# The SSD skip term moved from diagonal matmuls to GpSimd and VectorE, with other staging tiles and another order of filling units

## What was changed

The diagonal matmuls and their matrix go. GpSimd multiplies the chunk's `xs_tm` by the skip weight into a new f32 tile `xsD`, behind its product for the state, and VectorE adds `xsD` to `ybuf` ahead of the product with the gate (so `yb` is counted three times a chunk). The tiles in which the pieces M0 to M4 wait for their store are others (R, LT and qT hold none any more; xr and the two xl do), with the waits moved accordingly. The lists of filling units are in another order, `sp_rel` is called one unit later, and the normalisation of the conformer's convolution (`dve_cn`) runs ahead of the unit pt4 and not at the end of its stage.

```diff
 FILL_S = [
     [["o0"], ["o1"], ["q0"], ["o2"], ["o3"], ["q1"]],
-    [["o4"], ["o5"], ["q2"], ["o6"], ["o7"], ["yt0", "q3"]],
-    [["cg0"], ["ca0"], ["cg1", "ca1"], ["cg2"], ["ca2"], ["yt1", "cg3", "ca3"]],
+    [["o4"], ["o5"], ["q2"], ["cg0"], ["ca0"], ["yt0", "q3", "cg1"]],
+    [["o6"], ["o7"], ["ca1", "cg2"], ["ca2"], ["cg3"], ["yt1", "ca3"]],
...
 FILL_A = [
...
-    ["x9", "pv1", "x10", "c7", "z1", "c8", "pt4", "c9", "z2", "lr0", "pt5"],
-    ["x11", "pv2", "c10", "z3", "z4", "c11", "ct0", "ct1", "pt6", "z5", "ct2", "pt7", "ct3", "z6", "z7", "pv3"],
+    ["x9", "pv1", "z1", "c7", "z2", "c8", "pt4", "c9", "pt5", "lr0", "z3", "z4"],
+    ["x10", "pv2", "x11", "c10", "z5", "c11", "pt6", "ct0", "ct1", "z6", "pt7", "ct2", "ct3", "z7", "pv3"],
...
-        self.Mst = [self.R[:, 0, :], self.R[:, 1, :], V(self.gza, [[1, 2048]]), V(self.gzc, [[1, 2048]]),
-                    self.LT, V(self.qT, [[1, 2048]]), V(self.h01, [[1, 2048]]), V(self.Pm, [[1, 2048]]), V(self.cin, [[1, 2048]])]
+        xr, xl = self.xr_all.bitcast(BF16), [x.bitcast(BF16) for x in self.xl]
+        self.Mst = [V(self.gza, [[1, 2048]]), V(self.gzc, [[1, 2048]]), V(self.cin, [[1, 2048]]), V(xr, [[1, 2048]]),
+                    V(xr, [[1, 2048]], 2048), V(self.Pm, [[1, 2048]]), V(self.h01, [[1, 2048]]), V(xl[0], [[1, 2048]]),
+                    V(xl[1], [[1, 2048]])]
...
     def sp_unit(self, sp, u):
-        if u.name == "zc0":
+        if u.name == "zc1":
             self.sp_rel(sp, dn)
...
     def sp_xl(self, sp, use):
+            if n == 1:
+                self.kept(sp, self.layers[0], "M3")
+                self.kept(sp, self.layers[0], "M4")
...
     def pool_R(self, pool, n, p):
-        self.kept(pool, self.layers[0], "M0")
...
     def pool_S(self, pool, n, j):
+        Db = V(self.bv[l][:, 32:33], [[1, 16], [0, 64]])
         self.then_inc(pool.tensor_tensor(out=S3, in0=S3, in1=cdb, op=ALU.mult), "Sd")
+        self.wait_ge(pool, "xs", self.at("xs", n, j + 1))
+        self.wait_ge(pool, "yb", self.at("yb", n, 3 * j))
+        self.then_inc(pool.tensor_tensor(out=V(self.xsD, [[64, 16], [1, 64]]), in0=V(self.xs_tm, [[64, 16], [1, 64]]),
+                                         in1=Db, op=ALU.mult), "xsD")
...
     def pe_S(self, pe, n, j):
-        for b in range(8):
-            for hl in range(2):
-                pe.matmul(ps[:, 6 + b // 4, (b % 4) * 128:(b % 4 + 1) * 128], lhsT=xbcT[:, b, cs], rhs=self.dgD[:, hl, b, :],
-                          start=(b % 4 == 0 and hl == 0), stop=False)
         for hd in range(16):
             i = pe.matmul(ps[:, 6 + hd // 8, (hd % 8) * 64:(hd % 8 + 1) * 64], lhsT=self.LT[:, hd * 128:(hd + 1) * 128],
-                          rhs=self.xdt[:, hd * 64:(hd + 1) * 64], start=False, stop=(hd % 8 == 7))
+                          rhs=self.xdt[:, hd * 64:(hd + 1) * 64], start=True, stop=True)
...
     def act_S(self, act, n, j):
             self.wait_ge(act, "xdd", self.at("xdd", n, 2 * j))
-            self.kept(act, self.layers[0], "M2")
...
     def dve_S(self, dve, n, j):
             self.tt(dve, Sst, Sst, V(ps[:, 4, 0:1], [[1, 1024]]), ALU.add, "S")
+        self.wait_ge(dve, "xsD", self.at("xsD", n, j + 1))
+        self.wait_ge(dve, "yb", y0 + 1)
+        self.tt(dve, ybuf, ybuf, self.xsD, ALU.add, "yb")
         self.wait_ge(dve, "gz", self.at("gz", n, 8))
-        self.wait_ge(dve, "yb", y0 + 1)
+        self.wait_ge(dve, "yb", y0 + 2)
         self.tt(dve, ybuf, ybuf, self.gz[:, j, :], ALU.mult, "yb")
...
     def dve_A(self, dve, n, a):
         for i, u in enumerate(us):
             for hf in scale.get(i, []):
                 self.dve_P(dve, n, a, hf)
+            if u.name == "pt4" and n >= 0:
+                self.dve_cn(dve, n)
             self.dve_units(dve, [u])
...
-            if a == 2:
...
+    def dve_cn(self, dve, n):
```

More of the change, by code:

```diff
@@ L48 @@
     sig=4, cin=4, Dh=1, cvt=4, bn=8, lnl=1, lnr=1, nmr=1, cn=4, csl=4, yTc=4, R=2, lrs=9, s1=4, xs=4, Btm=4, ea=4,
-    xdt=4, cbm=4, lt=8, LT=8, xdd=8, M=8, yop=4, yo=4, ydp=4, yb=8, stp=4, S=4, Sd=4, Sbf=4, gs=8, gsl=4, gsr=4,
+    xdt=4, cbm=4, lt=8, LT=8, xdd=8, M=8, yop=4, yo=4, ydp=4, yb=12, stp=4, S=4, Sd=4, Sbf=4, xsD=4, gs=8, gsl=4, gsr=4,
     ys=8, yT=4, sc=16, mm=8, ngm=16, pex=32, es=8, den=16, psc=32, ptc=8, oT=4, xres=8, ssq=4, ssl=2,
@@ L253, in _alloc @@
         self.ybuf = sb("ybuf", [128, 1024], F32)
-        self.dgD = sb("dgD", [128, 2, 8, 128], BF16)
+        self.xsD = sb("xsD", [128, 1024], F32)
         self.yssd = sb("yssd", [128, 1024], BF16)
@@ L286, in _alloc @@
         self.taps = V(self.yT.bitcast(F32), [[1, 656]], 3072)
-        self.Mst = [self.R[:, 0, :], self.R[:, 1, :], V(self.gza, [[1, 2048]]), V(self.gzc, [[1, 2048]]),
-                    self.LT, V(self.qT, [[1, 2048]]), V(self.h01, [[1, 2048]]), V(self.Pm, [[1, 2048]]), V(self.cin, [[1, 2048]])]
+        xr, xl = self.xr_all.bitcast(BF16), [x.bitcast(BF16) for x in self.xl]
+        self.Mst = [V(self.gza, [[1, 2048]]), V(self.gzc, [[1, 2048]]), V(self.cin, [[1, 2048]]), V(xr, [[1, 2048]]),
+                    V(xr, [[1, 2048]], 2048), V(self.Pm, [[1, 2048]]), V(self.h01, [[1, 2048]]), V(xl[0], [[1, 2048]]),
+                    V(xl[1], [[1, 2048]])]
     def _sems(self, stack):
-        names = list(PER) + ["fu", "cst", "ini", "bvi", "cbi", "bld", "dgd"]
+        names = list(PER) + ["fu", "cst", "ini", "bvi", "cbi", "bld"]
         self.sem = {k: stack.enter_context(self.nc.semaphore("s_" + k)) for k in names}
@@ L417, in sp_xr @@
         if n == 0:
-            self.wait_ge(sp, "h", self.at("h", 0, 4))
+            self.kept(sp, self.layers[0], "M1")
+            self.kept(sp, self.layers[0], "M2")
         self.sp_mid(sp, n, j, [half])
@@ L761, in pe_S @@
         else:
-            self.wait_ge(pe, "yb", self.at("yb", n, 2 * j - 1))
+            self.wait_ge(pe, "yb", self.at("yb", n, 3 * j - 2))
         for b in range(8):
@@ L802, in pe_S @@
         self.wait_ge(pe, "M", self.at("M", n, 2 * j + 2))
-        self.wait_ge(pe, "dgd", 3 * (self.layers.index(self.steps[n][1]) + 1))
-        for b in range(8):
-            for hl in range(2):
-                pe.matmul(ps[:, 6 + b // 4, (b % 4) * 128:(b % 4 + 1) * 128], lhsT=xbcT[:, b, cs], rhs=self.dgD[:, hl, b, :],
-                          start=(b % 4 == 0 and hl == 0), stop=False)
         for hd in range(16):
             i = pe.matmul(ps[:, 6 + hd // 8, (hd % 8) * 64:(hd % 8 + 1) * 64], lhsT=self.LT[:, hd * 128:(hd + 1) * 128],
-                          rhs=self.xdt[:, hd * 64:(hd + 1) * 64], start=False, stop=(hd % 8 == 7))
+                          rhs=self.xdt[:, hd * 64:(hd + 1) * 64], start=True, stop=True)
         self.then_inc(i, "ydp")
@@ L832, in pe_A @@
             self.wait_ge(pe, "qT", self.at("qT", n, 4))
-            self.wait_ge(pe, "yb", self.at("yb", n, 7))
+            self.wait_ge(pe, "yb", self.at("yb", n, 10))
             self.wait_ge(pe, "pex", self.at("pex", n, 8 * a))
@@ L858, in act_units @@
                 self.wait_ge(act, "oT", self.at("oT", dn, 0))
-                self.kept(act, self.layers[0], "M1")
+                self.kept(act, self.layers[0], "M0")
                 o = act.activation(out=self.gza[:, i, :], in_=pb, func=AF.Silu)
@@ L889, in act_units @@
                 self.wait_ge(act, "yb", self.at("yb", dn, 0))
-                self.wait_ge(act, "dgd", 3)
                 o = act.activation(out=self.gz[:, j, (i // 4) * 512:(i // 4 + 1) * 512], in_=pb, func=AF.Silu)
@@ L932, in act_gs @@
     def act_gs(self, act, n, j):
-        self.wait_ge(act, "yb", self.at("yb", n, 2 * j + 2))
+        self.wait_ge(act, "yb", self.at("yb", n, 3 * j + 3))
         self.wait_junk(act)
@@ L956, in act_S @@
         self.wait_ge(act, "xdt", self.at("xdt", n, j))
+        self.wait_ge(act, "xsD", self.at("xsD", n, j))
         self.wait_ge(act, "lrs", self.at("lrs", n, 9))
@@ L977, in act_S @@
             self.act_gs(act, n, j - 1)
-        for p in range(2 if j < 2 else 0, 5):
+        for p in range(2 if j < 2 else 0, 6):
+            if (j, p) in ((1, 5), (2, 5)) and n + 1 < self.N:
+                self.act_norm(act, n + 1, j - 1)
             self.act_units(act, self.gaps[(n, "S", j, p)])
-        if n + 1 < self.N and j in (1, 2):
-            self.act_norm(act, n + 1, j - 1)
-        self.act_units(act, self.gaps[(n, "S", j, 5)])
     def act_A(self, act, n, a):
@@ L1009, in act_A @@
                     self.unit_done(act, "ht3", n + 1)
-                self.kept(act, self.layers[0], "M3")
+                self.kept(act, self.layers[0], "M2")
                 for hd in range(4 * hf, 4 * hf + 4):
@@ L1066, in dve_units @@
                     self.unit_done(dve, "ct3", dn - 1)
-                self.kept(dve, self.layers[0], "M4")
+                self.kept(dve, self.layers[0], "M1")
                 self.then_inc(dve.scalar_tensor_tensor(out=V(self.cin[:, i, 0:1], [[128, 4], [1, 128]]),
@@ L1138, in dve_h @@
```

(16 more changed lines are left out.)

## What the kernel has to compute

```python
xbc = jax.nn.silu(causal_depthwise_conv(xbc, conv_w, conv_b))
xs, Bs, Cs = _split(xbc, (SSD_WIDTH, SSD_GROUPS * SSD_STATE, SSD_GROUPS * SSD_STATE))
dtp = jax.nn.softplus(dt + dt_bias); A = -jnp.exp(a_log)
y = ssd_chunked(xs, dtp, A, Bs, Cs) + d_skip[:, None] * xs      # the skip term
y_ssd = gated_group_rmsnorm(y, z_ssd, ssd_norm_w, SSD_GROUPS)
...
y_attn = swa_gqa_sinks(qh, kh, vh, sinks) * jax.nn.silu(z_attn)
c = causal_depthwise_conv(ca * jax.nn.sigmoid(cg), dw_w, dw_b)
y_conf = jax.nn.silu(layernorm(c, ln_w, ln_b)) * jax.nn.silu(z_conf)
return jnp.concatenate([y_ssd, y_attn, y_conf], axis=-1) @ w_out   # plus the residual
```

## The kernel as it stood

| what | value |
|---|---|
| time, median of 3 runs | 3047.38 us (3045.31 to 3051.23) |
| the profiled execution, its own time / span of the profiled core | 3043.43 / 3042.4 us |
| TensorE busy | 2629.8 us, 86% |
| VectorE busy | 2006.3 us, 66% |
| ScalarE busy | 1545.0 us, 51% |
| GpSimd busy | 488.5 us, 16% |
| TensorE's wait for R on GpSimd, L785, 60 to 400 us | 33.3 us, once |
| TensorE's waits for LT on ScalarE, L785, 60 to 400 us | 43.8 us, 5 times |
| TensorE's waits for xbcin on VectorE, L668, 1000 to 2800 us | 37.1 us, 10 times |
| TensorE's waits for Pm on VectorE, L710, 1000 to 2800 us | 32.0 us, 14 times |
| mean granted clock of TensorE, profiled core | 0.950 |

### Profiler output for the unedited kernel

One profiled execution on the slowest core, in us unless ns is written; L12 is line 12 of the kernel. 1 busy time (PEld: TensorE's weight loads), 2 busy tenths in 40 slices (PEclk: granted clock), 3 DMA queues, 4 the chain that ended last, 5 costly groups with the idle time before them and its releaser, 6 DMA issues.

```text
span 3042.4 us, 55512 instructions; the slowest of 8 cores (3020.0 to 3042.4 us)
## 1 busy us (share of the span) xinstructions
PE 2629.8 (86%) x17920; PEld 1395.6 (46%) x17920; DVE 2006.3 (66%) x3340; ACT 1545.0 (51%) x3261; POOL 488.5 (16%) x795
## 2 busy tenths in 40 slices
PE   4359897989899899998999999898998989899985
PEld 2125453444545445454444545454454544445442
DVE  6256666766667666666776666777667677766664
ACT  2145463554546545464554546465564646546352
POOL 2110212121121211211111020211102111110201
PEclk9689998999999999999999999999999999999997
DMA  9974556584665757554445454455555455555443
GB/s 204 169 205 163 172 169 166 198 211 165 182 175 178 188 189 189 181 164 175 147 177 179 166 181 144 176 178 212 198 170 194 158 184 197 211 185 184 165 169 139
DMA packets 141929, 544.17 MB, mean 179 GB/s; under 512 B 51248, under 2 KB 51376, under 8 KB 100272
## 3 DMA queue, kind: packets, MB, share of 16 engines
q1 hardware_dynamic: 122688, 451.47, 44.8%
q0 software_dynamic: 18960, 89.15, 12.8%
HBM read 508.04 MB, written 95.42 MB: 198 GB/s over the span
## 4 chain that ended last, share of the span: by engine, by line
PE 57%; DVE 11%; DMA 10%; ACT 10%; issue 9%; another core or an unknown queue 1%; SPq 0%; DVEq 0%; ACTq 0%; POOL 0%; POOLq 0%
PE ps L662 16%; PE ps L654 14%; PE ps L668 5%; DMA ring<-wbf 5%; PE ps L702 3%; PE ps L688 3%; DMA wbf<-ring 2%; ACT Pm L1013 2%; DVE sm L1299 2%; PE ps L785 1%; PE ps L806 1%; ACT junk L938 1%; PE ps L710 1%; PE ps L787 1%
## 5 line engine op out<-in xcount | busy, mean ns | idle before, releaser
L662 PE MATMUL ps<-hT,ring 128*128 128x512 bf16 x4224 | 988.0, 381 | 48.8 <-ACT gzc L864 18.3
L662 PEld LDWEIGHTS ps<-hT,ring 128*128 128x128 bf16 x4224 | 403.4, 98 | 515.8 <-issue 70.1
L654 PE MATMUL ps<-ring,yT 128*128 128x512 bf16 x2048 | 462.9, 380 | 0.0
L668 PE MATMUL ps<-ring,hT 128*128 128x512 bf16 x1024 | 272.9, 418 | 62.9 <-DVE xbcin L1093 51.4
L654 PEld LDWEIGHTS ps<-ring,yT 128*128 128x128 bf16 x2048 | 196.1, 98 | 229.1 <-issue 2.3
L1093 DVE CAST xbcin<-ps 128x512 bf16<-128x512 f32 x192 | 132.3, 692 | 186.4 <-PE ps L662 169.5
L1013 ACT ACTIVATE Pm<-ps,sm 128x256 bf16<-128x256 f32 x512 | 236.0, 482 | 21.1 <-DVE sm L1303 20.7
L559 POOL TENSOR_TENSOR S<-S,ea 128x1024 f32<-128x1024 f32 x64 | 126.8, 1980 | 732.6 <-ACT Sbf L949 504.1
L688 PE MATMUL ps<-xbcin,ring 128*128 128x512 bf16 x720 | 195.5, 396 | 53.0 <-DMA ring<-wbf 44.8
L971 ACT ACTIVATE LT<-ps 128x1024 bf16<-128x1024 f32 x128 | 130.9, 1023 | 195.2 <-PE ps L787 186.1
L886 ACT ACTIVATE xbcT<-ps,pv 128x512 bf16<-128x512 f32 x192 | 132.1, 688 | 176.7 <-PE ps L688 175.1
(11 more groups left out here) (181 smaller groups left out, 4390.0 us busy)
## 6 DMA issues: line engine op xcount, KB each, us to landing
ring<-wbf SPq DMA_DIRECT2D x298, 1024.0 KB, 6.8
xmid<-xr POOLq DMA_DIRECT2D x128, 256.0 KB, 3.9
xl<-xmid SPq DMA_DIRECT2D x64, 512.0 KB, 6.4
ring<-wbf SPq DMA_DIRECT2D x30, 768.0 KB, 5.9
wbf<-wpack POOLq DMA_DIRECT2D x88, 256.0 KB, 7.5
xr<-x SPq DMA_DIRECT2D x64, 256.0 KB, 10.0
xr<-xmid SPq DMA_DIRECT2D x64, 256.0 KB, 9.4
y<-xl POOLq DMA_DIRECT2D x32, 512.0 KB, 3.8
```

The costliest lines, as they stand in the source:

```text
L654: m = pe.matmul(ps[:, bank, :], lhsT=yT[:, 8 * q + mi, cs], rhs=w3[:, mi, :], start=(q == 0 and mi == 0), stop=(q == 1 and mi == 7))
L662: m = pe.matmul(ps[:, bank, :], lhsT=s3[:, kc, c0:c0 + 128], rhs=hT[:, kc, :], start=(kc == 0), stop=(kc == 7))
L668: m = pe.matmul(ps[:, bank, :], lhsT=hT[:, kc, j * 128:(j + 1) * 128], rhs=s3[:, kc, :], start=(kc == 0), stop=(kc == 7))
```

## Timing with the edit

New time over old: 0.9883, so faster.

The changed kernel takes 3014.03 us (median) against 3047.24 us: 33 us less by the medians, and a ratio of 0.9883, 95% interval 0.9866 to 0.9900, which is 36 us. (The ratio leaves out one execution of the changed kernel, of 3109.16 us, in which half of the cores ran at a lower granted clock; the median counts it.) The profiled execution took 3013.43 us, with a span of 3012.4 us.

A forecast was written before the change was run, and what follows sets the result against it. TensorE was taken to set the pace in the SSD stages, and a chain of transfers at the start. The sum was 3047 - 57 + 20 - 8 - 5 = 2997 us, range 2950 to 3050 us.

The forecast's parts named there:

- sixteen matmuls less: SSD stages: removing each chunk's sixteen skip matmuls saves about 0.9 us, 57 us over 64 chunks, all on TensorE.
- VectorE's added and slowed work: SSD stages: 1.2 us addition and 0.8 to 1.5 us slowed bf16 work a chunk; 20 us reaches TensorE's path.
- the 130 to 170 forecast: VectorE over the whole kernel: 130 to 170 us of added and slowed work, most fitting into idle time.
- The rival: SSD stages: VectorE sets the pace, 1.5 us a chunk on TensorE's path, about 3085 us; slower had chance 0.19.
- 5 us from the reordered filling and the earlier normalisation: Attention stages: reordered filling units and the earlier normalisation take perhaps 5 us off.
- 8 us at the start: Kernel start: the 33.3 us wait for R goes, but transfers still hold the chain; filling units run earlier save 8 us.

## Looking back

### Why the prediction was right in its time, and where its terms were wrong

The main cause of the 33 us is the new order of the filling units, not the removal of the diagonal matmuls. The new order alone (with the matmuls put back; lists, place of the conformer's normalisation and staging tiles as in the changed kernel) gave 23 us, a ratio of 0.9924. The skip term moved alone, in the old order, made the kernel 23 us slower, 1.0075. Only in the new order does the move gain, and then about 12 us. The two lists do different things. With the matmuls in place, 1.2 of the 1.6 us that the new order takes off a step are in the attention stages. The new list of the SSD stages brings little there by itself, 0.4 us, but without it the changed kernel has nothing left of its gain (0.9990).

The forecast was 2997 us, from 2950 to 3050, and faster with a chance of 0.74. Direction and time came out, but the range reached from 97 us less to 3 us more and so held almost any gain, and the sum behind it is near by errors that cancel.

*Forecast: sixteen matmuls less, 0.9 us a chunk, 57 us, all of it on TensorE, which sets the pace of the SSD stages.* Mis-sized by a factor of two. With the skip term taken out altogether, against the new order with the matmuls, 29 us came back (0.9828 against 0.9924). The 0.9 us came in the first two SSD stages of a step (0.90 us each), 0.6 us in the third, and the fourth became 1.1 us longer. The step that failed is that TensorE sets the pace in all four stages. At the start of the fourth it waits for LT, the tile that ScalarE fills by an exponential, and arriving earlier it only waited longer: 4.35 us on average without any skip work, against 0.99 us in the kernel before. The chain behind it goes back to a transfer. LT waits for VectorE, VectorE for ScalarE's squares of the next step's rows, and these for the rows to land; they are fetched 9.7 us after the third stage opened in the new order, and 2.6 us before the change. Over the 112 fourth stages (14 steps on eight cores) without skip work, and as many with the new order alone, the length of the stage goes with that landing with a correlation of 0.97; no run fetched the rows earlier, so this link is read from the traces and not tried.

*Forecast: VectorE's added and slowed work puts 20 us on TensorE's path.* Right in size in the new order: the addition and the GpSimd product together cost 17 us (0.9883 against 0.9828), roughly 7 and 10, which the intervals do not separate. VectorE's extra busy time was 182 us, a little over the 130 to 170 forecast; beside two GpSimd products in a row one bf16 product took 4.20 us, not the 1.50 us seen before.

*The rival: VectorE comes to pace the SSD stages, and the kernel is slower.* This is what happens in the old order. The third stage there starts with VectorE still finishing the chunk before it (addition, gate, yT, the next step's rows); one more addition made TensorE's wait for LT 2.02 us against 0.68 us in one step, and likewise in the fourth (2.30 against 0.99 us on average). The third and fourth stages became 1.5 and 1.4 us longer, more than the 0.6 and 0.9 us that the first two gained. With the new SSD list the wait in the third stage is 0.00 us. That list spreads the conformer's units (cg, ca), each with work for ScalarE and VectorE, over two stages; that this is how it helps is read from the list and the waits, and the run shows that without the list the gain is gone (0.9990).

*Forecast: 5 us from the reordered filling and the earlier normalisation.* In proportion the term that was most wrong, in the safe direction: 23 us by the new order alone, the start included, and 20 us lost when only the attention list and the place of the normalisation were put back (0.9949 against 0.9883). The trace of the kernel before had rows to see it: at the start of the fourth attention stage VectorE was still at work on the third's leftovers, ScalarE stood idle for 6.96 us and TensorE waited for an eviction for 2.39 us. The forecast took TensorE's direct waits and not the chain behind them. The granted clock of that stage is not what changed: 0.87 on average before and after.

*Forecast: 8 us at the start.* The first step became 1.5 us shorter and the stretch ahead of it 1.5 us. The wait for R of 33.3 us went, and a wait of 31.9 us for the next weight transfer took its place, as the forecast's reason (the chain there is of transfers) says, only more fully; TensorE's waits for LT between 60 and 400 us grew from 43.8 to 54.3 us. No run changed the staging tiles alone.

The new order alone holds the start as well, so the terms are -29 us for the matmuls, +17 us for VectorE and GpSimd and -23 us for order and start: -36 us before rounding. They are differences between the same four kernels, so that they add up to the measured gain is no test of them. The forecast of -50 us took 28 us too much for the matmuls, 10 too little for order and start together (13 against 23) and charged 3 too much for VectorE. That the time came out near is in part luck, as these errors partly cancel.

### What to carry to other kernels

Work taken from the busiest engine is worth its duration only in the stages which that engine ends; take the wait that ends last in each stage, stage by stage, before multiplying by the number of stages. When work moves to another engine in an ordered program, look at what that engine still has queued at each stage's start, since one more instruction there delays the first of the next stage: the same move was 23 us of loss or 12 us of gain, by the order of the work around it. A list of units can also set when a queue issues its transfers: the list that freed the third SSD stage fetched the next step's rows 7 us later, and the fourth stage then waited for them. An idle time of an engine that is not the bottleneck (ScalarE's 6.96 us) can show where the bottleneck's later waits come from.

### What the runs showed of the hardware that was not expected

VectorE's product of two tiles in SBUF stood still while GpSimd computed, and through two GpSimd instructions in a row: 4.20 us for 0.69 us of work, over products of 1.91 us each. Nor is it this product alone: in the fourth attention stage a group of four scalings of 0.88 us took 7.62 us beside GpSimd's two products for R, 7.16 us:

```profile
1728.90 7.16 POOL L521 TENSOR_TENSOR R<-selm,xs_tm 128x2048 bf16<-128x2048 bf16 x2
1728.93 7.62 DVE L1292 TENSOR_SCALAR Pm<-Pm,sm 128x256 bf16<-128x256 bf16 x4
...
1736.69 1.01 PE L720 MATMUL ps<-identb,Pm 128*128 128x128 bf16 x8 [5.63 <-DVE Pm L1292]
```

The Trainium skill, page "SBUF — State Buffer", section "SBUF: two separate sides", says that the pair of ports which the two engines share is an exclusive lock, held for a whole instruction, taken by a VectorE instruction in a two-port mode, or with two inputs in SBUF against a GpSimd instruction that reads SBUF. The trace agrees, with the 4.20 and 7.62 us above.

TensorE's clock: in one step of the changed kernel, after a wait of 3.87 us at the start of the fourth SSD stage, the next matmuls ran at 1.2 GHz (eight in 3.62 us) for some 5 us, and then at 2.4 GHz again (eight in 1.89 us). After a wait of 2.02 us with the skip term moved alone, and of 3.04 us without any skip work, the next pair took its usual 0.59 us. The wait alone does not decide it: in the changed kernel's 112 fourth stages (14 steps on eight cores), 91 of them with a wait of 3.8 to 3.95 us, the next pair took 1.01 us in 72 and 0.59 us in 35. So the fourth SSD stage lost more than its wait: its granted clock was 0.91 on average after the change and 1.00 before.
